# Down projections of both feed-forwards: sixteen of 22 K tiles by seven block products

**Profiler page.** One profiled execution on the slowest core, in us unless ns is written; L12 is line 12 of the kernel. 1 busy time (PEld: TensorE's weight loads), 2 busy tenths in 40 slices (PEclk: granted clock), 3 DMA queues, 4 the chain that ended last, 5 costly groups with the idle time before them and its releaser, 6 DMA issues. The chain is left out here.

```text
span 3261.6 us, 66574 instructions
## 1 busy us (share of the span) xinstructions
PE 3111.5 (95%) x28370; PEld 2919.1 (89%) x28370; DVE 1480.2 (45%) x2051; ACT 988.0 (30%) x1744; POOL 1501.5 (46%) x1146
## 2 busy tenths in 40 slices
PE   7999977888898999999999999999999999999998
PEld 6988856777798999999999999777699999999997
DVE  5650045565566554543115434366646445552112
ACT  4222132333434333321002422256624333320004
POOL 4452144344215777674334565211135777673342
PEclk8999988999898999999999999999999999999999
DMA  6222142432651323227521353557522323338321
GB/s 206 82 82 96 49 129 75 144 125 96 217 180 55 102 97 104 96 98 297 198 82 71 98 155 108 179 189 235 165 72 73 106 98 110 96 106 326 132 82 59
DMA packets 344709, 413.61 MB, mean 127 GB/s; under 512 B 27832, under 2 KB 282385, under 8 KB 343400
## 3 DMA queue, kind: packets, MB, share of 16 engines
q1 hardware_dynamic: 334760, 374.20, 34.1%
q0 software_dynamic: 9664, 35.26, 3.5%
HBM read 274.54 MB, written 136.96 MB: 126 GB/s over the span
## 5 line engine op out<-in xcount | busy, mean ns | idle before, releaser
L780 PE MATMUL PS<-token_block,w_block 128*128 128x288 f32 x9408 | 1261.0, 296 | 12.8 <-POOL w_block L761 5.4
L780 PEld LDWEIGHTS PS<-token_block,w_block 128*128 128x128 f32 x9408 | 1252.5, 189 | 15.5 <-POOL w_block L761 6.1
L1097 PE MATMUL PS<-act_slot,w_down_split 128*128 128x384 f32 x3024 | 528.9, 336 | 3.2 <-DMA act_slot<-act_dram 3.2
L1097 PEld LDWEIGHTS PS<-act_slot,w_down_split 128*128 128x128 f32 x3024 | 527.8, 188 | 3.8 <-DMA act_slot<-act_dram 3.8
L761 POOL TENSOR_TENSOR w_block<-w_pair_raw,w_block 128x512 fp32r<-128x512 f32 x224 | 298.8, 1340 | 161.6 <-ACT w_block L757 123.5
L761 POOL TENSOR_TENSOR w_block<-w_sum,w_block 128x512 fp32r<-128x512 f32 x168 | 222.3, 1337 | 92.9 <-ACT w_block L757 92.9
L1328 DVE TENSOR_TENSOR xT<-xT,PS 128x1152 f32<-128x1152 f32 x48 | 65.0, 1354 | 411.0 <-PE PS L1097 411.0
L757 ACT CAST w_block<-w_pair_raw 128x512 fp32r<-128x512 f32 x224 | 137.0, 619 | 286.7 <-PE PS L780 249.7
L757 ACT CAST w_block<-w_sum 128x512 fp32r<-128x512 f32 x168 | 99.4, 620 | 352.4 <-POOL w_sum L750 223.6
L967 POOL CAST w_down_split<-w_down_raw 128x768 fp32r<-128x768 f32 (+2 forms) x48 | 44.6, 929 | 320.3 <-PE PS L1097 302.6
L745 POOL TENSOR_TENSOR w_sum<-w_pair_raw 128x512 f32<-128x512 f32 x56 | 87.9, 1569 | 171.0 <-DMA w_pair_raw<-in_ffn_w_gu_dram 119.3
(11 more groups left out here) (449 smaller groups left out, 5098.2 us busy)
## 6 DMA issues: line engine op xcount, KB each, us to landing
act_slot<-act_dram SPq DMA_DIRECT2D x44, 1152.0 KB, 13.1
w_pair_raw<-in_ffn_w_gu_dram SPq DMA_DIRECT2D x88, 512.0 KB, 5.1
act_dram<-ffn_act_high SPq DMA_DIRECT2D x44, 576.0 KB, 2.8
act_dram<-ffn_act_low SPq DMA_DIRECT2D x44, 576.0 KB, 3.9
cache_kT<-kT_dram SPq DMA_DIRECT2D x8, 2048.0 KB, 11.6
cache_v<-in_cache_c_v_dram SPq DMA_DIRECT2D x64, 256.0 KB, 4.8
xT<-xT_dram SPq DMA_DIRECT2D x24, 576.0 KB, 11.6
w_pair_raw<-in_c_w_qkv_dram SPq DMA_DIRECT2D x24, 512.0 KB, 5.1
```

The source lines that it names most:

```text
L780: m = nc.tensor.matmul(to[:, j], w, x[:, j * HN:(j + 1) * HN], start=(q < 3 and i == 0 and t == 0), stop=(q > 3 and i == 3 and t == 2), sk ...
L1097: m = nc.tensor.matmul(down_banks(u)[:, j], wd[u % 2][:, int(q == 2), k], x[:, int(q == 1), group(j)], start=(k == 0 and q == 0), stop=(k ...
```

**Old kernel.**

| what | before |
|---|---|
| median of three runs | 3268.07 us |
| profiled execution, its own time | 3263.29 us |
| its span, mean granted TensorE clock | 3261.6 us, 0.979 |
| TensorE matmul busy (PE) | 3111.5 us (95%) |
| TensorE weight load (PEld) | 2919.1 us (89%) |
| VectorE (DVE) | 1480.2 us (45%) |
| ScalarE (ACT) | 988.0 us (30%) |
| GpSimd (POOL) | 1501.5 us (46%) |
| moved by DMA | 413.61 MB, 127 GB/s |

**Task.**

```python
def _swiglu(h, w_gu, w_down):
    gate, up = jnp.split(h @ w_gu, 2, axis=-1)
    return (jax.nn.silu(gate) * up) @ w_down

# in _trunk, for each of the two layers, behind its mixer or attention:
        x = x + _swiglu(_rmsnorm(x, w['ffn_norm'][layer]), w['ffn_w_gu'][layer],
                        w['ffn_w_down'][layer]).astype(x.dtype)
```

**Change tried.** The first sixteen K tiles of each down product are made by seven block products: two rounds of eight K tiles, each with four pairs of output tiles, 168 matmuls of 288 columns a pair. The remaining six K tiles are one round of units as before (four, and the two by pieces, with the second feed-forward). For each two of the sixteen activation tiles VectorE makes four sums, and seven half tiles go to DRAM in float32, unsplit; they come back into the token blocks' places, where ScalarE makes the high parts (28 a round) and VectorE the low parts (28 a round). Only the last six activation tiles are split before they are stored. Per block product VectorE adds one to three times into xT.

```diff
@@ -762,6 +762,74 @@
                                      ).then_inc(self.low, 1)
 
 
+NS7 = 16
+DOWN_PAIRS = (((0, 4), (2, 7), (6, 1), (3, 5)), ((0, 1), (2, 3), (4, 5), (6, 7)))
+ND = 4 * len(DOWN_PAIRS)
+
+
+class DownWeights:
+
+
+
+    def __init__(self, e, ctx, weights, wts, spot):
+        self.nc, self.w, self.raw, self.blocks = e.nc, weights, wts.raw, wts.blocks
+        self.s1 = e.at("w_down_sum", [P, 4, P], spot)
+        self.came, self.summed, self.high, self.low = e.sem(ctx, "w_down_pair_in", "w_down_sums", "w_down_pair_high",
+                                                            "w_down_pair_low")
+
+    def quarter(self, side, h):
+        return self.raw[:, side].rearrange("p (i h) c -> p i h c", h=2)[:, :, h]
+
+    def source(self, q):
+
+        if q == 2:
+            return self.s1[:]
+        return self.quarter(*((0, 0), (0, 0), None, (1, 0), (0, 1), (1, 1), (0, 1))[q])
+
+    def load(self, sp, d):
+        if d:
+            sp.wait_ge(self.low, 7 * d)
+        r, p = divmod(d, 4)
+        for side in range(2):
+            c = DOWN_PAIRS[r][p][side] * P
+            sp.dma_start(self.raw[:, side], self.w[r * D:(r + 1) * D, c:c + P].rearrange("(k p) c -> p k c", p=P)
+                         ).then_inc(self.came, 16)
+
+    def high_part(self, act, d, q):
+        if q in (0, 4, 5):
+            act.wait_ge(self.came, 32 * (d + 1))
+        else:
+            act.wait_ge(self.summed, 4 * d + {2: 1, 3: 2, 1: 3, 6: 4}[q])
+        self.nc.scalar.copy(self.blocks[q][:, 0], self.source(q)).then_inc(self.high, 1)
+
+    def split(self, pool, d):
+
+        tt = self.nc.gpsimd.tensor_tensor
+        a0, a1, b0, b1 = self.quarter(0, 0), self.quarter(0, 1), self.quarter(1, 0), self.quarter(1, 1)
+
+        def low(q):
+            pool.wait_ge(self.high, 7 * d + q + 1)
+            tt(self.blocks[q][:, 1], self.source(q), self.blocks[q][:, 0], ALU.subtract).then_inc(self.low, 1)
+
+        pool.wait_ge(self.came, 32 * (d + 1))
+        if d:
+            pool.wait_ge(self.low, 7 * d)
+        tt(self.s1[:], b0, b1, ALU.add).then_inc(self.summed, 1)
+        pool.wait_ge(self.summed, 4 * d + 1)
+        tt(b0, a0, b0, ALU.subtract).then_inc(self.summed, 1)
+        low(0)
+        pool.wait_ge(self.summed, 4 * d + 2)
+        pool.wait_ge(self.low, 7 * d + 1)
+        tt(a0, self.s1[:], a0, ALU.subtract).then_inc(self.summed, 1)
+        for q in range(1, 5):
+            low(q)
+        pool.wait_ge(self.summed, 4 * d + 3)
+        pool.wait_ge(self.low, 7 * d + 5)
+        tt(a1, a1, a0, ALU.subtract).then_inc(self.summed, 1)
+        low(5)
+        low(6)
+
+
 def half_banks(PS, s):
...
@@ -802,8 +869,11 @@
     sg = e.at("ffn_gate", [P, T], at_["gate"])
     act_h = e.at("ffn_act_high", [P, T], at_["act"][0], F32R)
     act_l = e.at("ffn_act_low", [P, T], at_["act"][1], F32R)
-    slots = [e.at("act_slot", [P, 2, T], spot, F32R) for spot in at_["slots"]]
-    most = max(z - a for a, z in ROUNDS)
+    acts = [e.at("ffn_act", [P, T], spot) for spot in at_["act"]]
+    t_spare = e.at("act_sums", [P, T], at_["t_sums"])
+    slots = [e.at("act_slot", [P, 2, T], spot, F32R) for spot in at_["slots"][0:6]]
+    t_source = [[e.at("down_source", [P, HT], spot + HT * 4) for spot in four] for four in at_["tokens"]]
+    most = UNIT_K[1] - UNIT_K[0]
     wd_raw = [e.at("w_down_raw", [P, most, P], spot) for spot in at_["wd_raw"]]
...
+
+        def store_sums(i):
+            even, odd = acts
+            sp.wait_ge(t_sums, 4 * (i + 1))
+            for q, x in enumerate((first(even), first(t_spare), second(even), second(t_spare), first(odd), first(up),
+                                   second(odd))):
+                sp.dma_start(stored_t[i, q], x).then_inc(t_out, 16)
+
+        def load_sources(r, q):
+            if r:
+                sp.wait_ge(dmm, down_done(4 * r - 1, q))
+            else:
+                sp.wait_ge(mm, done(NP - 1, q))
+            for i in range(4):
+                sp.dma_start(t_source[q][i][:], stored_t[4 * r + i, q]).then_inc(t_in[q], 16)
+
...
@@ -888,60 +981,58 @@
         for p in range(NP):
             if p + 1 < NP:
                 wts.load(sp, p + 1)
-            if p and p + 1 < NP:
+            if p and p % 2 == 0 and p <= NS7:
+                store_sums(p // 2 - 1)
+            if p > NS7 and p + 1 < NP:
                 store_act(p - 1)
         sp.wait_ge(wts.low, wts.count(NP - 1, 5))
         sp.wait_ge(wts.summed, 4 * NP)
+        dw.load(sp, 0)
+        for q in range(7):
+            load_sources(0, q)
+            if q == 1:
+                store_act(NP - 2)
+            if q == 2:
+                sp.wait_ge(t_out, 16 * 7 * NS7 // 2)
+                load_x(7)
+            if q == 4:
+                sp.wait_ge(wts.low, 7 * NP)
+                sp.wait_ge(up_second, NP)
+                load_x(4)
+            if q == 5:
+                sp.wait_ge(up_first, NP)
+                load_x(0)
+        dw.load(sp, 1)
+        sp.wait_ge(gate_sum, NP)
+        load_x(2)
+        sp.wait_ge(act_lo, NP - NS7)
+        load_x(6)
+        load_x(1)
+        store_act(NP - 1)
+        sp.wait_ge(act_out, 32 * (NP - NS7))
+        load_x(3)
+        load_x(5)
+        for d_ in range(2, 5):
+            dw.load(sp, d_)
+        for q in range(7):
+            load_sources(1, q)
+        for d_ in range(5, ND):
+            dw.load(sp, d_)
+        sp.wait_ge(dw.low, 7 * ND)
         load_unit(0)
         load_unit(1)
         for q in range(3):
...
-        if follow:
-            for n in range(4, KT):
-                keep_last(n)
+            for n in range(KT):
+                sp.wait_ge(x_added, n + 1)
+                follow.tok.keep_x(sp, n)
             return
...
@@ -987,6 +1078,8 @@
             wts.make_sums(pool, p)
             for q in range(7):
                 wts.low_part(pool, p, q)
+        for d_ in range(ND):
+            dw.split(pool, d_)
...
@@ -1077,21 +1170,61 @@
             pe.wait_ge(up_second, p + 1)
             product(p, 6, range(4))
 
+        def down_pair(d):
+
+            r, p = divmod(d, 4)
+            for q in range(7):
+                pe.wait_ge(dw.low, down_done(d, q))
+                if q == 0:
+                    if d == 0:
+                        pe.wait_ge(up_first, NP)
+                    elif d % 2:
+                        pe.wait_ge(gate_first if d == 1 else x_down, NP if d == 1 else 9 * (d - 2) + 7)
+                    else:
+                        pe.wait_ge(x_down, 9 * (d - 1) + 8)
+                elif q == 1:
+                    if d == 0:
+                        pe.wait_ge(gate_sum, NP)
+                    else:
+                        pe.wait_ge(x_down, 9 * (d - 1) + (7 if d % 2 else 9))
+                elif q == 2:
+                    if d % 2:
+                        pe.wait_ge(x_down, 9 * (d - 1) + 8)
+                    elif d:
+                        pe.wait_ge(x_down, 9 * (d - 1))
+                elif q == 3:
+                    pe.wait_ge(x_down, 9 * d + 4)
+                elif q == 4:
+                    pe.wait_ge(x_down, 9 * d + 3)
+                elif q == 5:
+                    pe.wait_ge(x_down, 9 * d + 6)
+                else:
+                    pe.wait_ge(x_down, 9 * d + 5)
+                to, _ = down_tile(d, q)
+                for i in range(4):
+                    if p == 0:
+                        pe.wait_ge(t_low, (7 * r + q) * 4 + i + 1)
+                    for t in range(3):
+                        w = dw.blocks[q][:, int(t == 2), i]
+                        x = tok.lo(q, i) if t == 1 else tok.hi(q, i)
+                        for j in range(2):
+                            m = nc.tensor.matmul(to[:, j], w, x[:, j * HN:(j + 1) * HN], start=(q < 3 and i == 0 and t == 0),
+                                                 stop=(q > 3 and i == 3 and t == 2), skip_group_check=True)
+                m.then_inc(dmm, 1)
+
         def down(u):
-            (a, z), n = unit(u)
+            (a, z) = UNIT_K
...
@@ -1173,8 +1308,10 @@
 
         def high_act(p):
             act.wait_ge(multiplied, p + 1)
-            if p:
-                act.wait_ge(act_out, 32 * p)
+            if p > NS7:
+                act.wait_ge(act_out, 32 * (p - NS7))
+            else:
+                act.wait_ge(t_out, 16 * 7 * NS7 // 2)
             nc.scalar.copy(act_h[:], sg[:]).then_inc(act_hi, 1)
 
...
@@ -1224,15 +1361,57 @@
             block(p, 6)
             silu(p - 1)
             keep_p1(p)
-            high_act(p - 1)
+            if p > NS7:
+                high_act(p - 1)
             if p + 1 < NP:
                 for q in range(6):
                     block(p + 1, q)
-        silu(NP - 1)
-        high_act(NP - 1)
+
+        def down_block(d, q):
+            if d:
+                act.wait_ge(dmm, down_done(d - 1, q))
+            else:
+                act.wait_ge(mm, done(NP - 1, q))
+            dw.high_part(act, d, q)
+
+        def source_high(r, q):
```

(182 more changed lines are left out.)

79 lines of the change are left out of this document (40 added, 39 removed).

**Effect.** The edit cost 1.2% of the run time.

The kernel takes 3309.2 us with the change (3307.73 to 3313.32, four runs), against 3270.21 us without it on the same chip: a ratio of 1.0119, with a 95% interval of 1.0099 to 1.0139. It is 39 us slower, where 25 us less than before had been forecast.

What follows compares the result with a forecast made beforehand. TensorE was taken to set the time where the change acts. From 3268 us, 43 us less matmul time and 18 us more waits gave 3243 us, with 3228 to 3264 us for 8 in 10.

Steps and rivals of the forecast that it cites:

- 18 us more of waits: Waits at the starts of the down products' two rounds: about 9 us given back per feed-forward, 18 us in all.
- The work that TensorE saves: Down products: 201.5 us of old matmuls become 180.1 us per feed-forward, 21.4 us less each, 42.8 us in all.
- The first round's start: First down pair: block products 1, 3 and 5 wait, 5 to 8 us together in each feed-forward.
- The second round's start: Start of the down product's second round: waits of 2 to 3 us in each feed-forward.
- GpSimd's chain for a pair: Steady down pairs: estimated 22 to 23 us, about a pair, but some 10 us ahead, so little waiting over eight pairs.
- VectorE's low parts: Round starts: about 0.7 us per half tile, 20 us in all, in line with the last pair's work and additions awaiting xT.
- DMA: Round starts: 8.3 MB of half tiles while one pair's blocks come free, 370 GB/s, which doesn't fit.
- The forecast of the slower side: Round starts hold TensorE 12 us or more, GpSimd's chain adds 1 us a pair: 48 + 16 against 43, 3289 us; slower 0.08.

**Why the prediction was wrong.**

**The main cause.** The prediction had 43 us less matmul time and 18 us more of waits, which gave 3243 us; 3309.2 us came. The change is slower because TensorE stands for 55.4 us in front of the down pairs (the pairs of output tiles that the new block products make), at the starts of their two rounds; the old matmuls waited 3.2 us. On top of that its matmuls take some 21 us more than at full pace, most of it at the lower clock behind those waits. Together that is more than the 47 us that the seven block products would save at full pace. The waits have two parts that cover each other. One is the order of the in-order lists. SyncE sent the half tiles (the sums of halves of the activations, which come back from DRAM unsplit) behind weights, and ScalarE made their high parts behind weight blocks that waited for GpSimd. The other is VectorE's 28 low parts a round (each is a half tile less its high part), which fall in with its additions and are slowed by GpSimd. The waits went from 55.4 us to 42.2 us with both lists rearranged and all work kept (43.8 us with ScalarE's alone), to 44.4 us with the low parts out, and to 14.9 us with both. The times went from 1.0119 of before to 1.0026, 1.0063 and 0.9970. The 1.0026 may owe up to some 11 us to a faster pace of gate and up that the last section tells of.

**The work that TensorE saves: right at full pace.** The prediction took 403 us for the old matmuls and 360 us for the new, at 0.134 us each. In busy time the new ones took 377.4 us, so 25.5 us were saved and not 42.8. In undisturbed stretches the down pairs do even a little better. These are windows of the changed kernel in the first down product. The columns are the stretch and its length, the busy time of PE, PEld, DVE, ACT and POOL with the number of instructions, then the granted clock, the DMA share and GB/s:

```profile
1530.00:1550.00 20.00, 13.22 (x81) 13.01 (x80) 16.59 (x15) 8.74 (x14) 14.46 (x9) 0.74 0.00 1
1550.00:1600.00 50.00, 50.00 (x377) 50.00 (x376) 15.20 (x21) 7.90 (x14) 25.36 (x21) 1.00 0.37 114
1600.00:1620.00 20.00, 11.52 (x87) 11.28 (x85) 4.99 (x8) 5.10 (x9) 11.24 (x10) 0.89 0.74 254
1620.00:1640.00 20.00, 17.00 (x115) 16.82 (x116) 20.00 (x23) 11.04 (x20) 8.88 (x6) 0.86 0.80 264
1640.00:1660.00 20.00, 13.04 (x79) 12.64 (x78) 14.87 (x15) 7.39 (x13) 13.50 (x9) 0.83 0.01 2
1660.00:1720.00 60.00, 60.00 (x453) 60.00 (x452) 18.30 (x25) 9.54 (x16) 32.49 (x26) 1.00 0.27 86
```

453 matmuls in 60 us are 0.1325 us each, and 2688 of them would be about 356 us.

**The clock: not in the sum at all.** In the same rows the granted clock is 1.00 wherever TensorE was busy throughout (2.4 GHz), and 0.74 to 0.89 in each window with a wait in it. Right behind a wait of 6.78 us at the first round's start, which ends at 1541.60, it is 0.50, which is 1.2 GHz, and a few us later 1.00 again:

```profile
1541.60:1543.60 2.00, 2.00 (x8) 2.00 (x9) 1.64 (x2) 0.99 (x1) 0.35 (x1) 0.50 0.00 0
1543.60:1545.60 2.00, 2.00 (x11) 2.00 (x10) 1.36 (x1) 1.08 (x3) 1.24 (x1) 0.50 0.00 0
1545.60:1547.60 2.00, 2.00 (x11) 2.00 (x11) 0.04 (x1) 0.79 (x2) 1.86 (x2) 0.60 0.00 0
1547.60:1549.60 2.00, 2.00 (x17) 2.00 (x16) 1.99 (x2) 0.59 (x1) 1.48 (x2) 1.00 0.00 0
```

The down pairs took 377.4 us and not 356 us, which is 21 us. By the start times in the trace, 145 of the 2688 matmuls came at 0.236 us and not at 0.133, nearly all of them in eight groups right behind the longer waits; that makes 15 us. The rest is mostly the first and last matmuls of the stretches that the waits cut. With the waits down to 14.9 us (lists rearranged, low parts left out) the down pairs took 363.1 us, and the clock at the first round's start was 1.00. So a wait here costs about 1.4 times its length (1.3 to 1.5 times over the seven kernels with down pairs, the change and the six runs made from it). The Trainium skill says in "TensorE: Matmul & The Clock Gate", section "HAM oscillation — how this bites in real kernels", that gaps in which TensorE waits can bring the lower clock back, and that the matmuls behind them then start at it. These runs agree.

**The first round's start: a little short.** 5 to 8 us of waits were forecast for it in each feed-forward. It was 9.3 us, and 2.25 us more in the last gate and up pair, where VectorE's sum stood behind the first four low parts.

**The second round's start: this is the term that failed.** 2 to 3 us were forecast and 18.5 us came, in each feed-forward; that makes 32 us more than forecast over the two feed-forwards. The prediction had added up the work of each engine and the traffic. It had found that they fit in the steady pairs, and it priced the starts by the traffic and VectorE's work. It had seen that GpSimd's chain for a pair (its weights' landing, four sums, seven low parts) is about as long as the pair, but had let it off since it "runs some 10 us ahead". It had not asked whose lists wait for that chain. It is the weights' landing and GpSimd's third sum that ScalarE waited for, 7.87 and 4.70 us, before it touched the half tiles. By then VectorE had stood for 11.45 us, with an addition behind it in its list that TensorE needed. Nor was the chain ahead. Its third pair's weights stood in SyncE's list behind two xT tiles (xT is the sum that the products are added to) that waited for the last activation's stores, and were sent only at 1559.9 us, 7 us after GpSimd was done with the second pair. From the sending of the fourth pair's weights, at 1583.7 us, to GpSimd's last low part of them, at 1604.7, it took 21.0 us, against 22.3 us of TensorE for a pair, so little of the delay was made good by the fifth.

**VectorE's low parts: sized too small.** 0.7 us each and 20 us a round were forecast, by half of a low part of 1152 columns; 30 us a round came. Each took 1.13 us from start to end on average (as they overlap a little, 112 of them kept VectorE busy for 119.9 us), and 0.80 us with GpSimd's work cut to a quarter. VectorE's additions of the same 576 columns, which read one operand from PSUM, took 0.75 us in every kernel. The Trainium skill, "SBUF — State Buffer", section "Who interferes with whom", gives the rule: a VectorE instruction with two inputs in SBUF contends with a GpSimd instruction that reads SBUF, and one with at most one input there (outside of some faster modes) does not. The numbers agree with it, as the low part reads two operands from SBUF and the addition only one.

**DMA: not what made most of the waits.** With the lists rearranged and the low parts left out, the full 8.3 MB a round still moved, at up to 396 GB/s, and the waits of the down pairs were 14.9 us. So the traffic alone doesn't make 55 us of them. It has a part in what is left: at the first round's start of that kernel ScalarE stood 12.3 us for half tiles to land. How much of the 14.9 us it makes wasn't separated, as no kernel was run that brings less of the half tiles.

**The forecast of the slower side** had the mechanism half right and its weight wrong. It named round starts of 12 us or more, 48 us over the four of them; 9.3 and 18.5 us came, 55.5 us over the four. It added 16 us for a GpSimd chain longer than a pair, which did not come as such: between the rounds' starts 504 and 552 matmuls ran without a wait. The slower side had a chance of 8%. It looked for the place where half tiles stand behind other things in the DMA queue; they do so in the lists of SyncE and ScalarE too, and additions stand behind their low parts in VectorE's. That its 3289 us lies nearer to the 3309.2 us than the forecast does is partly luck, since it had no term for the clock or the low parts beside GpSimd.

Even with the lists rearranged and VectorE's low parts gone the kernel was 0.3% faster only. Of the 47 us, 12 still go in additional waits of the down pairs, 7 in their slow matmuls, and 9 in the six K tiles behind them (7.0 us of waits for stored activations, 2.4 us of busy time). Another 12 us go in gate and up (1270.6 us busy where it was 1261.0, and 2.5 us of waits), most of it by the pace of the last section.

**What to carry to other kernels.**

Before you take work off the engine that sets the time, write down for each in-order list (the engines' and the DMA queue's) what stands ahead of each entry that the new stage needs first, and what that entry waits for. Sums of busy time fit here and told nothing. Entries of two chains that alternate in one list tie the chains together, and it takes a look at every list that they share to find the one that holds: rearranging SyncE's alone left 62.7 us of waits where 55.4 were (1.0151 of before), ScalarE's alone left 43.8 us (1.0070), both left 42.2 us (1.0026). With the order mended, ask whether the work behind it still fits at that place: here VectorE's low parts did not. And price a wait of TensorE at more than its length, since the matmuls behind it can come at the lower clock.

**What the runs showed of the hardware that had not been expected.**

The seven block products of gate and up run at one of two paces, at a full granted clock and with the same TensorE instructions. Windows of before, in the first and in the second feed-forward:

```profile
1100.00:1200.00 100.00, 100.00 (x752) 100.00 (x751) 51.27 (x47) 31.51 (x46) 70.85 (x52) 1.00 0.28 93
2550.00:2600.00 50.00, 50.00 (x387) 50.00 (x386) 24.38 (x23) 16.10 (x24) 40.33 (x30) 1.00 0.28 92
```

That is 7.52 and 7.74 matmuls in a microsecond. With the change both stages went at the slower pace, and so they did with ScalarE's list alone rearranged and with VectorE's low parts left out. With both lists rearranged the first was fast (772 matmuls in 100 us) and the second slow; with GpSimd's work cut both were fast. Over the 3528 matmuls behind the first pair of one stage it makes about 12 us. It is some 11 of the 46 us between the two profiled spans, and may be part of the scatter of the runs of before (3257 to 3285 us in one series). What sets it stayed open; it comes and goes in stages whose TensorE work no experiment touched. With two such stages, single profiles of this kernel should not be compared to better than some 20 us.
